# Conditioning sums moved out of the first FFN into the mixer and beside output slabs, and the whole first FFN computed by seven products

**Trace summary.** The page is one execution under the profiler, slowest core; times in us unless marked ns, Lnnn a source line. Parts: engine busy times, 40 slices in busy tenths (PEclk is TensorE's granted clock), DMA queues, the critical chain, the costliest instruction groups (busy, mean ns, idle before and its releaser), DMA issues.

```text
span 2333.7 us, 34757 instructions
## 1 busy us (share of the span) xinstructions
PE 2257.9 (97%) x14301; PEld 1912.8 (82%) x14301; DVE 1398.3 (60%) x1792; ACT 1035.2 (44%) x1545; POOL 367.4 (16%) x164
## 2 busy tenths in 40 slices
PE   6999999999999999999999999999999999999998
PEld 4777888788889986668998998888777788998897
DVE  4756755543347765547883676645467435884484
ACT  4546554443215544436552445334355324553352
POOL 0346447347790000000000000000000000000000
PEclk9999999999999999999999999999999999999999
DMA  7433232334452324321333232222211222233232
GB/s 309 138 110 135 104 132 91 123 113 181 181 209 89 116 73 162 127 73 55 109 109 114 85 127 99 88 72 72 90 55 55 82 99 73 91 109 127 90 106 94
DMA packets 40762, 260.56 MB, mean 112 GB/s; under 512 B 4432, under 2 KB 6832, under 8 KB 10416
## 3 DMA queue, kind: packets, MB, share of 16 engines
q1 hardware_dynamic: 40624, 258.59, 30.7%
HBM read 256.42 MB, written 2.15 MB: 111 GB/s over the span
## 4 chain that ended last, share of the span: by engine, by line
PE 79%; DVE 8%; ACT 5%; issue 2%; POOL 2%; DMA 0%; DVEq 0%; ACTq 0%
PE D L301 10%; PE D L302 10%; PE D L303 10%; PE D L1693 7%; PE D L1695 7%; PE D L1694 7%; PE D L1458 2%; PE D L2942 2%; PE D L1460 2%; PE D L1459 2%; DVE lo L366 2%; PE D L2944 1%; PE D L2943 1%; PE D L1477 1%; ACT hi L362 1%
## 5 line engine op out<-in xcount | busy, mean ns | idle before, releaser
L366 DVE TENSOR_TENSOR lo<-raw,hi 128x2048 fp32r<-128x2048 f32 (+3 forms) x131 | 290.1, 2215 | 198.4 <-ACT hi L362 198.2
L362 ACT ACTIVATE hi<-raw 128x2048 fp32r<-128x2048 f32 (+3 forms) x131 | 230.0, 1756 | 326.7 <-PE D L303 240.0
L301 PE MATMUL D<-hH,lo 128*128 128x512 f32 x560 | 227.7, 407 | 6.2 <-DVE lo L366 6.2
L302 PE MATMUL D<-hL,hi 128*128 128x512 f32 x560 | 221.1, 395 | 0.0
L303 PE MATMUL D<-hH,hi 128*128 128x512 f32 x560 | 221.0, 395 | 0.0
L1693 PE MATMUL D<-tH,lo 128*128 128x256 f32 x768 | 216.3, 282 | 0.5 <-issue 0.5
L1695 PE MATMUL D<-tH,hi 128*128 128x256 f32 x768 | 216.2, 282 | 0.0
L1694 PE MATMUL D<-tL,hi 128*128 128x256 f32 x768 | 216.2, 282 | 0.0
L375 POOL TENSOR_TENSOR adar<-adar 128x1024 f32<-128x1024 f32 (+2 forms) x120 | 213.4, 1779 | 9.4
L373 POOL TENSOR_TENSOR adar<-adar,small 128x2048 f32<-128x2048 f32 x40 | 154.4, 3861 | 322.3 <-DVE zi L1344 185.2
L1693 PE MATMUL D<-hH,lo 128*128 128x256 f32 x576 | 162.6, 282 | 2.3 <-ACT D L1776 2.3
(11 more groups left out here) (547 smaller groups left out, 5429.2 us busy)
## 6 DMA issues: line engine op xcount, KB each, us to landing
raw<-in_slabs SPq DMA_DIRECT2D x185, 1024.0 KB, 4.8
adar<-in_ada SPq DMA_DIRECT2D x42, 1024.0 KB, 4.7
fw<-in_ada SPq DMA_DIRECT2D x6, 1024.0 KB, 22.7
x<-in_xin SPq DMA_DIRECT2D x2, 1024.0 KB, 8.9
dt<-bcast SPq DMA_DIRECT2D x8, 256.0 KB, 3.3
dtb<-bcast SPq DMA_DIRECT2D x8, 256.0 KB, 3.4
qd<-bcast SPq DMA_DIRECT2D x8, 256.0 KB, 4.0
out<-x SPq DMA_DIRECT2D x8, 256.0 KB, 2.2
```

Source lines behind the costliest of these rows:

```text
L301: T_.matmul(o, lo[s.slot][:, w], H[:, k, :], start=(k == 0), stop=False)
L302: T_.matmul(o, hi[s.slot][:, w], L[:, k, :], start=False, stop=False)
L362: S_.activation(hi[s.slot][:, 0:n], raw[s.slot][:, 0:n], ACT.Copy).then_inc(hi_ready, 1)
L366: V_.tensor_tensor(lo[s.slot][:, 0:n], raw[s.slot][:, 0:n], hi[s.slot][:, 0:n], ALU.subtract).then_inc(lo_ready, 1)
```

**Old kernel.**

| what | before |
| --- | --- |
| time, median of 3 runs | 2338.65 us (2337.58 to 2339.44) |
| the profiled execution: its own time / its span | 2335.52 us / 2333.7 us |
| TensorE (PE) busy | 2257.9 us, 97% of the span |
| VectorE (DVE) / ScalarE (ACT) busy | 1398.3 us / 1035.2 us |
| GpSimd (POOL) busy | 367.4 us |
| one sum on GpSimd, means | 3861 ns (L373) + 3 x 1779 ns (L375) |
| one sum's four matmul records on TensorE (L529) | 0.50 us |
| one ada load, issue to landing, median | 4.7 us |
| DMA, mean over the span | 112 GB/s |
| TensorE's waits in the first FFN | 1.8 us, 0.9 us, 0.5 us |

**Task.**

```python
for layer in range(2):
    mod = silu(c) @ ada_w[layer] + ada_b[layer]          # (1024) @ (1024, 6144): one column sum per output
    shift_m, scale_m, gate_m, shift_f, scale_f, gate_f = split(mod, 6)
    h = rmsnorm(x, norm_mix_g[layer]) * (1 + scale_m) + shift_m
    x = x + gate_m * (gdn_mixer(h, ...) if layer == 0 else mla_mixer(h, ...))
    h = rmsnorm(x, norm_ffn_g[layer]) * (1 + scale_f) + shift_f
    x = x + gate_f * ((silu(h @ w_gate[layer]) * (h @ w_up[layer])) @ w_down[layer])   # d_ff = 2816
...  # final norm, then the third block, with one more FFN of the same size
```

**Patch.** The 28 sums that follow the first ones go into the mixer, nine, six, six and seven for the four head pairs. The remaining twelve stand four each beside the last groups of four slabs of the mixer, of the first FFN and of the second mixer: `final_pe` takes a function `also` that it calls ahead of its second and third slab and of each half of the fourth. GpSimd's last addition writes into a tile of its own (`adas`, later `late`), so that a load waits for the sum two before it and no longer for TensorE. The first FFN is run by `quick_pe`, `quick_act` and `quick_dve`; `ffn_pe`, `ffn_act` and `ffn_dve` are gone (the last two are cut here). The order of loads changes with it, and the second layer's vectors are closed in three steps.

```diff
--- before.py
+++ after.py
@@ -47,7 +47,8 @@
 ADA_L = 24
 ADA_SKEW = 6
 ADA0 = 8 - ADA_SKEW
-ADA_P = 5
+ADA_PAIR = (9, 6, 6, 7)
+ADA_FFN = ADA0 + 28 + N_OUT
 
 V = {}
 def _vec(name, n, at=[0]):
...
@@ -186,6 +187,7 @@
         egl = sb("egl", [P, 2, NT], scope=gdn)
         go = sb("go", [P, KC, T], scope=gdn)
         lvl = sb("lvl", [P, 7 * P], i32, gdn)
+        adas = sb("adas", [P, 1, 2 * P], scope=gdn)
         tkr = go[:, 0, :].rearrange("p (a n) -> p a n", n=GH * NT)
         tk = tkr.rearrange("p a (h t) -> p a t h", t=NT)
...
@@ -208,6 +210,7 @@
         ffn.close()
 
         mla = ExitStack()
+        late = sb("late", [P, 8, 2 * P], scope=mla)
         craw = sb("craw", [P, 6, T], scope=mla)
         cH = sb("cH", [P, 5, T], f32r, mla)
@@ -366,29 +369,29 @@
             V_.tensor_tensor(lo[s.slot][:, 0:n], raw[s.slot][:, 0:n], hi[s.slot][:, 0:n],
                              ALU.subtract).then_inc(lo_ready, 1)
 
+        def ada_to(a):
+
+            return adas[:] if a.b < ADA_FFN else late[:, a.b - ADA_FFN:a.b - ADA_FFN + 1]
+
         def ada_chunks(pool, chain, a):
 
             r3 = adar[a.slot].rearrange("p (k n) -> p k n", k=KC)
             pool.wait_ge(ada_in[a.slot], a.prior(1, 16))
             chain.link(nc.gpsimd.tensor_tensor(r3, r3, cact.unsqueeze(2).to_broadcast([P, KC, 2 * P]), ALU.mult))
-            for n in (4, 2, 1):
-                last = nc.gpsimd.tensor_tensor(r3[:, 0:n], r3[:, 0:n], r3[:, n:2 * n], ALU.add)
-                if n > 1:
-                    chain.link(last)
-            last.then_inc(ada_sum, 1)
+            for n in (4, 2):
+                chain.link(nc.gpsimd.tensor_tensor(r3[:, 0:n], r3[:, 0:n], r3[:, n:2 * n], ALU.add))
+            if ADA0 < a.b < ADA_FFN:
+                pool.wait_ge(ada_done, a.plus(0))
+            nc.gpsimd.tensor_tensor(ada_to(a), r3[:, 0:1], r3[:, 1:2], ALU.add).then_inc(ada_sum, 1)
 
         def ada_pool(pool, chain):
 
-            n = GH // 2 * ADA_P
-            for k in range(n):
-                if k % ADA_P == 0:
-                    pool.wait_ge(gg["xx"], 14 * (k // ADA_P) + 2)
-                ada_chunks(pool, chain, Slab(ADA0 + k))
-
-            def body(i):
-                for j in range(2):
-                    ada_chunks(pool, chain, Slab(ADA0 + n + j, i, 2))
-            loop(pool, (2 * ADA_L - 8 - n) // 2, body, chain, 6)
+            for p in range(GH // 2):
+                pool.wait_ge(gg["xx"], 14 * p + 2)
+                for j in range(ADA_PAIR[p]):
+                    ada_chunks(pool, chain, Slab(ADA0 + sum(ADA_PAIR[:p]) + j))
+            for a in range(ADA0 + sum(ADA_PAIR), 2 * ADA_L - ADA_SKEW):
+                ada_chunks(pool, chain, Slab(a))
 
         ADA_FIRST = ((0, 4), (1, 5), (2, 6), (3, 7))
         first_bank = (D[2][:, 1, 0:4], D[3][:, 0, 0:4], D[2][:, 0, 0:4], D[3][:, 0, 0:4])
@@ -527,7 +530,7 @@
             pe.wait_ge(ada_sum, a.plus(1 - ADA0))
             for m in range(2):
                 last = T_.matmul(D[3][:, 1, bass.ds(at(2 * (a.b + ADA_SKEW) + m, a.i, 2 * a.step), 1)],
-                                 adar[a.slot][:, m * P:(m + 1) * P], ones[:, 0:1], start=True, stop=True)
+                                 ada_to(a)[:, 0, m * P:(m + 1) * P], ones[:, 0:1], start=True, stop=True)
             last.then_inc(ada_done, 1)
 
         def load_slab(sp, s, src=None):
@@ -537,7 +540,11 @@
                          if s.i is not None else slabs[s.b if src is None else src, :, :]).then_inc(slab_in[s.slot], 16)
 
         def load_ada(sp, a):
-            if a.b >= 2:
+            if a.b in (ADA_FFN, ADA_FFN + 1):
+                sp.wait_ge(slab_done, Slab(G_MIN - N_OUT - 1).plus(1))
+            if a.b >= ADA0 + 2:
+                sp.wait_ge(ada_sum, a.plus(-1 - ADA0))
+            else:
                 sp.wait_ge(ada_done, a.plus(-1))
             sp.dma_start(adar[a.slot][:], ada[bass.ds(a.plus(ADA_SKEW), 1), :, :].rearrange("a p n -> p (a n)")
                          ).then_inc(ada_in[a.slot], 16)
@@ -593,9 +600,10 @@
 
         half_bank = lambda s, h, m: D[3][:, 0, TH[h]] if m else D[s.slot][:, h, 0:HT]
 
-        def final_pe(pe, base, kc, H, L, ready, f, begun=False):
+        def final_pe(pe, base, kc, H, L, ready, f, begun=False, also=lambda j: None):
             for j in range(N_OUT - 1):
                 s = Slab(base + j)
+                also(j)
                 if j == 0 and not begun:
                     product_first(pe, s, kc, 2, H, L, ready)
                 elif j:
@@ -604,6 +612,7 @@
             pe.wait_ge(lo_ready, s.plus(1))
             pe.wait_ge(bank_free[s.slot], s.prior())
             for h in range(2):
+                also(N_OUT - 1 + h)
                 for m in range(2):
                     if h and m:
                         pe.wait_ge(x_added, 6 * f + 5)
@@ -1501,7 +1510,7 @@
                 x = p + 1
                 front = x < GH // 2
                 qp = qs[p % 2]
-                ada_at = lambda j: ada_pe(pe, Slab(ADA0 + ADA_P * p + j))
+                ada_at = lambda j: ada_pe(pe, Slab(ADA0 + sum(ADA_PAIR[:p]) + j))
                 lv_fill = 3 if p in (0, 3) else 2
                 late = 1 if p == 0 else 0
 
@@ -1590,8 +1599,10 @@
                         else:
                             w("zz", 12 * p + 2 * (lv - 2) + m + 1)
                         level_product(lv, m, D[2], zi, pb).then_inc(gg["qq"], 1)
-                    if lv in ((3, 4, 5, 6) if p else (2, 3, 4, 6)):
-                        ada_at(lv - 3 if p else min(lv - 2, 3))
+                    if p and lv in (2, 3, 5, 6):
+                        ada_at((2, 3, 5, 6).index(lv))
+                    elif p == 0 and lv > 1:
+                        ada_at(lv - 2)
                     fill(lv_fill)
                 for m in range(2):
                     w("xx", 14 * p + 13 + m)
@@ -1634,8 +1645,12 @@
                         if t:
                             T_.matmul(blk(D[2], b), st[:, 2 * ((t - 1) % 2) + m], blk(qd, b), start=True, stop=False)
                         last = T_.matmul(blk(D[2], b), vn[:, m], blk(att, b), start=(t == 0), stop=True)
-                    if t == (2 if p else 1):
-                        ada_at(4)
+                    if p == 0:
+                        ada_at(5 + t)
+                    elif t in (0, 2):
+                        ada_at(4 + t // 2)
+                    elif p == 3 and t == 3:
+                        ada_at(6)
                     if front:
                         fill(2)
                     elif t < 2:
@@ -1670,8 +1685,8 @@
 
         NORD = 2
         N7 = ((N_GUA - NORD) // 2, N_GUB // 2)
-        Q7 = lambda f, part: 2 * (N7[1] + (f - 1) * sum(N7) + part * N7[0])
-        RUN = lambda f, part: 2 * f + part - 1 if f else 0
+        Q7 = lambda f, part: 2 * (f * sum(N7) + part * N7[0])
+        RUN = lambda f, part: 2 * f + part
         quarter = lambda t_: t_[:].rearrange("p (a k m n) -> p a k m n", a=2, k=4, m=2)
         column = lambda t_, m: t_[:].rearrange("p (k m n) -> p k m n", k=KC, m=2)[:, :, m, :]
         blocks = lambda t_, o: t_[:, o:o + T].rearrange("p (k n) -> p k n", n=P)
@@ -1997,13 +2012,16 @@
             g += N_DNA
             close = sevens_pe(pe, g, Q7(f, 1), N7[1], lambda k: None)
             g += 2 * N7[1]
-            final_pe(pe, g, FB, aH, aL, hidden(FA // 2, {1: close}), n)
+            beside = (lambda j: ada_pe(pe, Slab(ADA_FFN + j - 1), 2) if j else None) if f == 0 else lambda j: None
+            final_pe(pe, g, FB, aH, aL, hidden(FA // 2, {1: close}), n, also=beside)
 
         def quick_act(act, base, f, nf):
             s = Slab(base)
             act.wait_ge(slab_done, s.plus(1))
             S_.activation(sg[:], D[s.slot][:], ACT.Silu).then_inc(bank_free[s.slot], 1)
             g = base + NORD
+            if f < 2:
+                act.wait_ge(ada_sum, (ADA_FFN - ADA0, 2 * ADA_L - 8)[f])
             diff_hi(act, f, 0)
             diff_hi(act, f, 1)
             before_act(act, g, Q7(f, 0))
@@ -2036,6 +2054,9 @@
                 diff_lo(dve, f, 3)
             sevens_dve(dve, g, Q7(f, 0), N7[0], f, 0, NORD // 2, early)
             g += 2 * N7[0]
+            if f == 1:
+                mod_dve(dve, chain, 11 * KC, 12 * KC, 2 * ADA_L - ADA_SKEW)
+                dve.wait_ge(mod_ready, 4)
             add_dve(dve, g, N_DNA - 2, 1, gate)
             for j in (N_DNA - 2, N_DNA - 1):
                 s = Slab(g + j)
@@ -2048,78 +2069,6 @@
             if ahead is not None:
                 ahead()
             final_dve(dve, g + 2 * N7[1], gate, 2 * f + 1)
-
-
-        def ffn_pe(pe, base, f, hb, n, ada_base=None):
-            hidden = lambda off, also: lambda k: hidden_pe(pe, 11 * f + off, k, also)
-            linear_pe(pe, base, N_GUA, KC, 2, hH, hL,
-                      lambda s: product_halves(pe, s, hb, {3: lambda: ones_half(pe, n - 1, 1)}), ada_base)
-            for j in range(N_DNA):
-                s = Slab(base + N_GUA + j)
-                if j == 0:
```

(135 more changed lines are left out.)

**Predicted.** The prediction took TensorE as the limit in the first FFN. It summed -9 + 14 + 14, less 2 to 3 us of swallowed waits, to +16 us: 2355 us, slower, with a range of 2342 to 2364.

**After the run.** Slower: a run takes 1.6% more time than it did.

The changed kernel took 2377.58 us (median of 4 runs, 2376.65 to 2379.56) against 2339.05 us before: 1.0163 times the time before, with a 95% interval of 1.0151 to 1.0176. It is 38.5 us slower; 16 had been forecast, and the time lies outside the range.

What follows compares the result with a forecast made beforehand.

Steps and rivals of the forecast that it cites:

- The first FFN is bound by TensorE: First FFN up to its last group: TensorE is the limit; 328.2 us against the second FFN's 309.1, 19.1 us between them.
- The 20 moved sums cost TensorE their 10 us again: Mixer and output slabs: 20 sums at 0.5 us are only moved, so about 9 us are really gained.
- The ninth sum of the first pair comes late: First head pair: its load waits behind slab 10's; TensorE waits 12 us, perhaps 3 more for the seventh and eighth sums.
- the forecast's sum took 14 for the two together: First head pair: the late ninth sum and the seventh and eighth enter the total as +14 us.
- In the last group of the first FFN the first sum costs 12 us, the fourth 2: First FFN's last group: first sum's load behind a slab load, 12 us; fourth behind the last slab's split, some 2 more.
- the 15 that the forecast gave every sum: Any sum: some 15 us from issue of its load to TensorE's product, 9.2 us of it on GpSimd.
- The pauses swallow 2 to 3 us of ordinary waits: Whole kernel: TensorE's pauses for late sums absorb 2 to 3 us of ordinary waits, taken off the total.
- The sums beside the first and the third group of output slabs are early and cost nothing: Output slabs of both mixers: the sums beside the first and third groups are early; no waits in the total.
- the 16 that each had with its products: First pair and first FFN's last group: 14 us of waits each, plus 0.5 us on TensorE per moved sum.

**Why the prediction was right in its direction and wrong in its size.**

The main cause: the sums' work on GpSimd was moved to places where it stands on TensorE's path, in two ways, and only one of them had been forecast. TensorE waited 33.0 us for sums that came too late (0.8 us before), and GpSimd's instructions held up those of VectorE that TensorE waits for. With one load moved ahead in the queue and four sums asked for later by TensorE, only 6.0 us of waits for sums were left, and the kernel still took 2358.7 us, against 2337.6 before; with the arithmetic of GpSimd left out as well it took 2321.0 us. The same arithmetic left out of the kernel before saved 2.8 us. So it costs 38 us where the change has put it (4.8 of them in a part of the program that is the same in both, so perhaps 33), and had cost 3 where it stood.

Step by step, each step of the forecast in a few words and then what was measured:

- The first FFN is bound by TensorE and will take as long as the second FFN, 309.1 us. Right: 309.1 us after 328.2, 19.1 us gained.
- The 20 moved sums cost TensorE their 10 us again, so only 9 are gained. Too careful: with GpSimd's arithmetic left out on either side the moved sums cost about 4 us and the gain is about 14.
- The ninth sum of the first pair comes late, as its load stands behind a slab's: 12 us, and 3 for two others (the forecast's sum took 14 for the two together). The mechanism and the waits were right: 11.5, and 1.1 + 2.2 us. Moving that one load ahead of the slab's took the kernel from 2377.6 to 2368.3 us. But the stretch grew by 19.8 us: 14.8 of waiting, 2 for the products of the four more sums, and 5 for slower matmuls, as the granted clock was 0.71 and 0.60 in the 20 us from 180 on, less 2.2 of a wait that is gone.
- In the last group of the first FFN the first sum costs 12 us, the fourth 2. The first was 12.5, the fourth 5.7: from the issue of its load (854.4 us) to the end of its last addition (872.6) it took 18 us and not the 15 that the forecast gave every sum, since GpSimd needed 11.3 us for it, 3 more than for a sum with VectorE out of its way. The group grew by 24.3 us, 18.2 of them waits, 2 products, and 4 slower matmuls. With the four products asked for later the kernel took 2361.2 us, 16.4 less.
- The pauses swallow 2 to 3 us of ordinary waits. One such wait is gone, of 2.2 us for `vs` in the first pair, and none stood in the last group before. What the forecast left out is the other sign: a long pause was followed by the lower clock, which took back more than that. In the first pair (from 85 us on), the first output slabs and the last group of the first FFN TensorE's busy time rose by 17.9 us, and 6 of these are the products of twelve more sums; the other 12 are an estimate of what the lower clock cost. With TensorE kept busy through one wait by spare matmuls, 1.9 us came back in the slab behind, while the whole kernel took 2377.8 us, no less than without them, since the next sum was late anyway.
- The sums beside the first and the third group of output slabs are early and cost nothing. This is the step that failed. The sums were in time, and the first group still grew from 48.9 to 58.9 us, and the second mixer, at whose end GpSimd now makes four sums, from 193.6 to 200.0. GpSimd had been counted only by when its results come, and not by what it does to others while it works. VectorE's subtraction for `hL` took 2.4 us instead of 0.65 there, and TensorE stood 6.2 us for it, at the lower clock behind that (0.66 between 450 and 460 us); in the second mixer TensorE's waits for `pr` grew from 4.1 to 8.3 us. With GpSimd's arithmetic left out the first group took 48.7 us.

How the miss is made up can be read from the profiled executions, which lie 41.2 us apart where the terms of the forecast give 16.4. With 0.5 us for each moved sum, they give 2 us for the first group of output slabs and 2 for the second mixer with its own; measured were 10.0 and 7.9. That is 14 of the 25 us. The last group of the first FFN is 8 us and the first pair 4 us over the 16 that each had with its products; the 2.5 us for the pauses come on top, and the other head pairs and the untouched rest took 4 us less than forecast. The direction was not luck: the waits for late sums alone, 33.0 us, are more than the 14 us gained.

Where they stood before, the sums cost almost nothing. Half of them lay beside the first FFN's chains of long matmuls, whose operands had been made well ahead (TensorE waited 3.2 us in all there), and the FFN took as long with GpSimd's arithmetic as without. The other half lay in the head pairs, five in each. The change left the FFN for places in which TensorE takes what VectorE has just made.

What stays open: the load moved ahead and the sums asked for later gave 18.9 us together and 9.3 + 16.4 = 25.7 us apart. In the profiled execution 4.8 us of the shortfall lie in the part of the program that no edit touches, and the runs of that kernel spread over 8 us. How much of the 33 us of late sums comes itself from GpSimd being held up by VectorE was not tried apart. GpSimd's rows give an estimate: an undisturbed sum takes 8.2 us, and the five late ones took 9.6, 9.5, 8.5, 8.7 and 11.3, so some 6 of the 33 us by this count.

**What to carry to other kernels.**

Work moved to an idle engine has three prices: when its result comes (follow the load through the order of its queue, behind whatever that queue waits for), what its own instructions do to the engine that they collide with, and what TensorE's clock does behind a wait. Look for the instructions of VectorE that TensorE waits for in a stretch before GpSimd is given work there. With half of the 40 sums beside a long chain of ready matmuls and half in the head pairs their arithmetic cost 3 us; with 28 in the head pairs it cost 8 us there, and the twelve beside slabs whose operands TensorE takes as they are made cost 27. And an in-order queue makes every load as late as the slowest one ahead of it: one load moved ahead of one other was worth 9.3 us here.

**What the runs showed of the hardware.**

In these rows some instructions of VectorE that start behind one of GpSimd don't share with it: they stand until the other ends, and GpSimd does the same behind VectorE. In the second mixer of the changed kernel, timelines of VectorE and of GpSimd:

```profile
1033.30 2.29 DVE L369 TENSOR_TENSOR lo<-raw,hi 128x2048 fp32r<-128x2048 f32 x1 [1.59 <-ACT hi L365]
...
1036.82 2.45 DVE L2476 TENSOR_SCALAR pr<-pr,small 128x384 f32<-128x384 f32 x1
...
1047.42 1.98 DVE L2476 TENSOR_SCALAR pr<-pr,small 128x128 f32<-128x128 f32 x1
...
1053.96 3.74 DVE L2476 TENSOR_SCALAR pr<-pr,small 128x384 f32<-128x384 f32 x1
...
1072.12 0.42 DVE L2476 TENSOR_SCALAR pr<-pr,small 128x384 f32<-128x384 f32 x1
...
1034.18 4.88 POOL L380 TENSOR_TENSOR adar<-adar,small 128x2048 f32<-128x2048 f32 x1 [161.58 <-DMA adar<-in_ada]
...
1043.67 5.65 POOL L380 TENSOR_TENSOR adar<-adar,small 128x2048 f32<-128x2048 f32 x1
...
1053.87 3.60 POOL L380 TENSOR_TENSOR adar<-adar,small 128x2048 f32<-128x2048 f32 x1
```

The same 384 columns take 0.42 us alone and 3.74 us when they start 0.09 us behind a GpSimd instruction of 3.60: they end at 1057.70 us, and it ended at 1057.47. The other two end at 1039.27 and 1049.40, within 0.3 us of GpSimd's ends at 1039.06 and 1049.32. How long the instruction itself is matters little: 128 columns took 1.98 us. The other way round, GpSimd's multiplication at 1034.18 us began while VectorE was splitting a slab until 1035.59, and took 4.88 us instead of 3.60. VectorE's instructions with an operand in PSUM went at full speed in the same stretch (`hL` from a PSUM bank 0.68 us at 1045.79). The Trainium skill says this in "SBUF — State Buffer", section "Who interferes with whom": VectorE and GpSimd share a pair of SBUF ports by an exclusive lock, taken by an instruction of VectorE with two SBUF inputs (against one of GpSimd that reads SBUF) or in a mode that uses both ports, and whoever issues first keeps it for the whole instruction. The rows agree, with subtractions of two SBUF tiles (0.65 us alone, 2.4 beside GpSimd) as with the scaling of one.

Waits of TensorE of 11.5 and 12.5 us were followed by matmuls at the lower clock level (granted 0.60 and 0.52 in the 10 us in which they end, 0.63 us for a record of 0.39), and so was the chain of short waits for `hL`, none over 3.9 us (0.66). With TensorE kept at work through the wait of 12.5 us it stayed at 1.00.
